# Two transformer blocks on one core: more expert buffers, and a second block that starts on unnormalised rows

## What was changed

Four things are done. (1) Experts 2 and 3 of the odd quads' first halves get the buffers `up_odd_c` and `up_odd_d`, and the loads are put in another order. (2) The second block's projection is cut into other units. The first two (`vvf`, `qka`) work on transposed rows that have the gains but not the norm's scale (`raw_hi`, `raw_lo`); the scale is multiplied into their results, and into the rows for the later units (`renorm`), on sums that GpSimd makes after the first unit has been evacuated. GpSimd alone splits the first unit, in place, from a stage of its own. (3) The sums of the two token tiles are finished one after the other. (4) In both attentions the transposes of head h-1 stand ahead of the logits of head h.

```diff
     for h in range(HEADS + 1):
+        if h >= 1:
+            at("pt", h - 1)
         if h < HEADS:
             at("qk", h)
-        if h >= 1:
-            at("pt", h - 1)
...
-    steps.append({"op": "between"})
-    steps.append({"op": "norm", "i": 2})
-    steps.extend(unit("kvc", 0, [0, 1], 2))
-    at("cum")
...
-    steps.extend(unit("qka", 0, [0, 1]))
-    steps.extend(unit("vaqb", 0, [0, 1]))
-    gates = unit("kbvb", 0, [0, 1]) + unit("qc", 0, [0, 1], 2 * KT)
+    steps.append({"op": "norm", "i": 2})
+    steps.append({"op": "between"})
+    steps.extend(unit("vvf", 0, [0, 1], 3))
+    fills = unit("qka", 0, [0, 1])
+    steps.append(fills[0])
+    at("rrow")
+    steps.append({"op": "renorm"})
+    steps.append(fills[1])
+    fills = unit("kbvb", 0, [0, 1])
+    steps.append(fills[0])
+    at("cum")
+    steps.append(fills[1])
...
+    gates = unit("qbkc", 0, [0, 1], 2) + unit("qc", 0, [0, 1], 2 * KT)
...
+        up_odd_c = at_kib("up_odd_c", 96, [P, KT // 2, UNIT])
+        up_odd_d = at_kib("up_odd_d", 152, [P, KT // 2, UNIT])
+        first_stage = at_kib("first_stage", 80, [P, KT * UNIT])
+        raw_hi = at_kib("raw_hi", 144, [P, KT, S], r32)
+        raw_lo = at_kib("raw_lo", 152, [P, KT, S], r32)
...
         def expert_up(p, half, j):
-            return up_odd[:, j, :, :] if (p, half) == (1, 0) and j < 2 else moe_up[half][:, j, :, :]
+            if (p, half) == (1, 0):
+                return up_odd[:, j, :, :] if j < 2 else (up_odd_c, up_odd_d)[j - 2][:, :, :]
+            return moe_up[half][:, j, :, :]
...
                 with eng.Fori(0, QUADS // 2 - 1) as i:
                     for p in range(2):
-                        load_later_ups(i * 2 + 1 + p, 1 - p, i * 2 + 1 + p + it0)
+                        eng.wait_ge(up_a, i * 2 + 1 + p + it0)
+                        load_up(i * 2 + 2 + p, p, 0)
+                        eng.wait_ge(up_full, i * 2 + 1 + p + it0)
+                        load_up(i * 2 + 1 + p, 1 - p, 1)
                         eng.wait_ge(down_b, i * 2 + 1 + p + it0)
                         load_down(i * 2 + 2 + p, p)
-                        if p == 1:
-                            load_up(i * 2 + 3, 1, 0, low)
...
+            eng.wait_ge(norm_tr, 8)
+            load_up(1, 1, 0, range(2, 3))
             eng.wait_ge(pj_full, where["router", 0] + 1)
+            load_up(1, 1, 0, range(3, 4))
             load_down(1, 1, high)
             load_rest(0)
...
-                for half in range(2):
-                    eng.wait_ge((y_a, y_b)[half], it + 2)
-                    for t in range(NT):
+                for t in range(NT):
+                    for half in range(2):
+                        if t == 0:
+                            eng.wait_ge((y_a, y_b)[half], it + 2)
                         last = mm(ps[:, 4 + 2 * t + half, :], spread[:, t * P:(t + 1) * P],
...
-                last.then_inc(scattered, 1)
+                    last.then_inc((scat0, scattered)[t], 1)
...
-                for t in range(NT):
-                    ts(xs_tok[:, t, :], h_tok[:, t, :], rstd2[:, t:t + 1], None, ALU.mult).then_inc(xs_ready, 1)
+                eng.sem_inc(rstd2_ready, 1)
+                step(ts(scale_q, rstd2, SCALE2, None, ALU.mult))
+                eng.wait_ge(norm_tr, 12)
...
+            def renorm():
+                wait_read(eng, "at", "rrow", 0)
+                part = lambda x, c: x[:, 2 * c:2 * c + 2, :]
+                def scale(c):
+                    eng.wait_ge(xn_sum, c + 1)
+                    tt(part(merged, c), part(merged, c), r_row[:, :].unsqueeze(1).broadcast_to([P, 2, S]), ALU.mult).then_inc(xn_mul, 1)
+                scale(0)
+                for c in range(4):
+                    if c < 3:
+                        scale(c + 1)
+                    eng.wait_ge(xn_act, c + 1)
+                    tt(part(x_lo, c), part(merged, c), part(x_hi, c).bitcast(fp32), ALU.subtract).then_inc(xn_lo, 1)
...
                 elif s["op"] == "between":
...
+                    wait_read(eng, "pj", "vvf", 1)
+                    for c in range(4):
+                        part = slice(2 * c, 2 * c + 2)
+                        eng.tensor_tensor(merged[:, part, :], raw_hi[:, part, :].bitcast(fp32), raw_lo[:, part, :].bitcast(fp32),
+                                          ALU.add).then_inc(xn_sum, 1)
```

More of the change, by code:

```diff
@@ L171, in schedule @@
     steps.append({"op": "moe"})
-    steps.append({"op": "between"})
-    steps.append({"op": "norm", "i": 2})
-    units_one = len(units)
-    steps.extend(unit("kvc", 0, [0, 1], 2))
+    units_one = len(units)
+    for half in range(2):
+        steps.append({"op": "split", "unit": units_one, "half": half})
+    for half in range(2):
+        steps.append({"op": "split", "unit": units_one + 1, "half": half})
+    steps.append({"op": "norm", "i": 2})
+    steps.append({"op": "between"})
+    steps.extend(unit("vvf", 0, [0, 1], 3))
[6 more added lines that the diff above has]
+    steps.append(fills[0])
     at("cum")
+    steps.append(fills[1])
     for h in range(HEADS_B):
         at("cumrow", h)
-    steps.extend(unit("qka", 0, [0, 1]))
-    steps.extend(unit("vaqb", 0, [0, 1]))
-    gates = unit("kbvb", 0, [0, 1]) + unit("qc", 0, [0, 1], 2 * KT)
+    gates = unit("qbkc", 0, [0, 1], 2) + unit("qc", 0, [0, 1], 2 * KT)
     for g in range(3):
@@ L206, in schedule @@
     for s in steps:
[L207 to L210, removed]
+        n = s.get("unit") if s["op"] == "pj" else None
+        if n is not None and n + 1 not in (units_one, units_one + 1, len(units)):
             if s["first"]:
@@ L237, in schedule @@
             u = units[s["unit"]]
-            s["pool"] = s["half"] == 1 and (u["name"], u["i"]) in POOL_SPLITS
+            s["pool"] = u["name"] == "vvf" or s["half"] == 1 and (u["name"], u["i"]) in POOL_SPLITS
     return units, units_one, steps, counts, where
@@ L353, in two_blocks @@
         wi = cell(NT * IDX_HEADS).rearrange("p (t h) -> p t h", t=NT)
-        ss, ms, rstd, nwt, half_neg, ss_g, rstd2 = [cell(NT) for _ in range(7)]
+        ss, ms, rstd, nwt, half_neg, ss_g, rstd2, scale_q = [cell(NT) for _ in range(8)]
         freq, sinks, b_f = cell(2), cell(8), cell(4)
@@ L481, in staged, with split_pair, ff_pair, hi_count @@
         def staged(n):
+            if n == units_one:
+                return first_stage[:, :]
             return stage[:, units[n]["stage"], :]
+        def split_pair(n):
+            if n < units_one:
+                return w_hi[:, n % STAGES, :], w_lo[:, n % STAGES, :]
+            return ff_pair(n % STAGES)
+        def ff_pair(slot):
+            return (w_lo[:, 0, :], w_lo[:, 1, :]) if slot == 0 else (w_hi[:, 1, :], w_hi[:, 0, :])
+        def hi_count(n, half):
+            return 2 * n + half + 1 - (2 if n > units_one else 0)
         def staged3(n, cols=UNIT):
             return staged(n)[:, 0:KT * cols].rearrange("p (k c) -> p k c", c=cols)
-        def parts(n, cols=UNIT):
-            return [w[:, n % STAGES, 0:KT * UNIT // cols * cols].rearrange("p (k c) -> p k c", c=cols) for w in (w_hi, w_lo)]
+        def parts(pair, cols=UNIT):
+            return [w[:, 0:KT * UNIT // cols * cols].rearrange("p (k c) -> p k c", c=cols) for w in pair]
         def ff_stage(p):
@@ L499, in ff_down_pair @@
                 return down_hi9[:, :], down_lo9[:, :]
-            return w_hi[:, 0, 0:2 * D], w_lo[:, 0, 0:2 * D]
+            return tuple(x[:, 0:2 * D] for x in ff_pair(0))
         def ff_down_stage(p):
@@ L555, in load @@
                     eng.dma_start(staged3(n), w[:, :, i * UNIT:(i + 1) * UNIT]).then_inc(full, 16)
[L556 to L561, removed]
+                elif name == "vvf":
+                    dst = staged3(n, WIDTH[name])
+                    eng.dma_start(dst[:, :, 0:256], w_in2[:, :, VA0:VA0 + 256]).then_inc(first_in, 16)
+                    eng.dma_start(dst[:, :, 256:384], w_in2[:, :, VC0:VC0 + 128]).then_inc(first_in, 16)
+                    eng.dma_start(dst[:, :, 384:388], w_in2[:, :, FB0:FB0 + 4]).then_inc(first_in, 16)
+                elif name == "qbkc":
+                    dst = staged3(n, WIDTH[name])
+                    eng.dma_start(dst[:, :, 0:256], w_in2[:, :, QB0:QB0 + 256]).then_inc(full, 16)
+                    eng.dma_start(dst[:, :, 256:384], w_in2[:, :, KC0:KC0 + 128]).then_inc(full, 16)
+                elif name in ("qka", "kbvb"):
+                    c = {"qka": 0, "kbvb": 1024}[name]
                     eng.dma_start(staged3(n), w_in2[:, :, c:c + UNIT]).then_inc(full, 16)
@@ L622, in load_up @@
                     src = w_up[half][:, e, :, :].rearrange("p e k n -> p (e k n)")
-                    eng.dma_start(expert_up(p, half, j).rearrange("p k n -> p (k n)"), src).then_inc(moe_in[4 if (p, half) == (1, 0) and j < 2 else half], 16)
+                    eng.dma_start(expert_up(p, half, j).rearrange("p k n -> p (k n)"), src).then_inc(moe_in[4 if (p, half) == (1, 0) else half], 16)
             def load_down(q, p, experts=range(QUAD)):
```

(111 more changed lines are left out.)

94 lines of the change are left out of this document (56 added, 38 removed).

## The computation

```python
# end of block one: 2 of 32 experts for each token
hdn = lax.ragged_dot(xs, w_e_in, group_sizes)      # 1024 -> 512 in each expert
act = jax.nn.silu(gate_h) * up_h
ys = lax.ragged_dot(act, w_e_out, group_sizes)     # 256 -> 1024
h = h + zeros.at[tok_sorted].add(ys * gates)
x = rms_norm(h, norm_f_g)
# head of block two
hn = rmsnorm(x, ln1)
proj = hn @ w_in    # qa ka va | qb kb vb fb | qc kc vc | ga gb gc
o_a = moba_attention(qa, ka, va)         # 4 heads of width 64
o_b = forgetting_attention(qb, kb, vb, fb + b_f)   # 4 heads
o_c = sliding_window_sink_attention(qc, kc, vc)    # 8 heads, 2 of k and v
```

## Baseline

| what | before |
|---|---|
| time, median of 3 | 981.58 us (981.45 to 986.12) |
| profiled execution | 983.36 us, span 981.6 us |
| PE, DVE, ACT, POOL busy | 88%, 51%, 40%, 8% |
| HBM read | 215.44 MB, 221 GB/s over the span; 422 GB/s in 340 to 520 us |
| PE waits for expert weights | 44.3 us in 12 waits |
| granted clock, 548 to 552, 552 to 572, 572 to 576, 576 to 580 us | 0.70, 0.50, 0.82, 1.00 |

### One profiled run, no edit

One profiled execution on the slowest core, in us unless ns is written; L12 is line 12 of the kernel. 1 busy time (PEld: TensorE's weight loads), 2 busy tenths in 40 slices (PEclk: granted clock), 3 DMA queues, 4 the chain that ended last, 5 costly groups with the idle time before them and its releaser, 6 DMA issues.

```text
span 981.6 us, 14775 instructions
## 1 busy us (share of the span) xinstructions
PE 865.4 (88%) x5993; PEld 716.8 (73%) x5993; DVE 503.7 (51%) x781; ACT 388.2 (40%) x523; POOL 81.4 (8%) x105
## 2 busy tenths in 40 slices
PE   4899998999996896668666699999989999999996
PEld 4899798999984441333312499988878799999995
DVE  5798667645655210111100644455557557666674
ACT  5333544464322111111111625545552356656462
POOL 1122001120000000000000000211115000000000
PEclk9999999899998898898888689999999999999998
DMA  6755463244569699999999736443352827564711
GB/s 205 258 184 196 147 233 112 87 172 172 172 252 424 279 423 422 422 422 422 422 421 353 135 122 161 162 140 118 118 141 86 288 81 254 170 214 139 242 47 43
DMA packets 93875, 217.50 MB, mean 222 GB/s; under 512 B 16455, under 2 KB 43973, under 8 KB 81537
## 3 DMA queue, kind: packets, MB, share of 16 engines
q1 hardware_dynamic: 93137, 215.32, 60.8%
q10 hardware_dynamic: 576, 1.18, 0.4%
q0 software_dynamic: 112, 0.30, 0.3%
HBM read 215.44 MB, written 1.34 MB: 221 GB/s over the span
## 4 chain that ended last, share of the span: by engine, by line
PE 63%; DMA 16%; DVE 10%; ACT 4%; issue 3%; SPq 3%; POOL 0%; DVEq 0%; ACTq 0%
PE ps L742 15%; PE ps L744 15%; PE ps L743 14%; DMA moe_ring<-in_w_expert_in 14%; PE ps L1045 6%; PE ps L979 5%; DVE w_lo L1408 3%; ACT w_hi L1130 1%; DMA stage<-in_w_in 1%; PE ps L904 1%; PE ps L958 1%; DMA stage_b<-in_w_up 1%; PE ps L889 1%; SPq L623 1%; PE ps L994 1%
## 5 line engine op out<-in xcount | busy, mean ns | idle before, releaser
L742 PE MATMUL ps<-x_hi,w_hi 128*128 128x256 f32 x1008 | 290.8, 288 | 6.3 <-DVE w_lo L1408 4.3
L743 PE MATMUL ps<-x_lo,w_hi 128*128 128x256 f32 x1008 | 287.8, 285 | 0.0
L744 PE MATMUL ps<-x_hi,w_lo 128*128 128x256 f32 x1008 | 287.7, 285 | 0.0
L742 PEld LDWEIGHTS ps<-x_hi,w_hi 128*128 128x128 f32 x1008 | 196.3, 195 | 9.2 <-DVE w_lo L1408 5.7
L743 PEld LDWEIGHTS ps<-x_lo,w_hi 128*128 128x128 f32 x1008 | 196.1, 195 | 0.3
L744 PEld LDWEIGHTS ps<-x_hi,w_lo 128*128 128x128 f32 x1008 | 195.9, 194 | 0.0
L1408 DVE TENSOR_TENSOR w_lo<-stage,w_hi 128x2048 fp32r<-128x2048 f32 (+2 forms) x72 | 162.1, 2291 | 56.1 <-ACT w_hi L1130 54.4
L1130 ACT ACTIVATE w_hi<-stage 128x2048 fp32r<-128x2048 f32 (+2 forms) x74 | 133.1, 1849 | 63.1 <-PE ps L744 55.8
L979 PE MATMUL ps<-moe_ring,qk 128*32 128x512 f32 x448 | 72.5, 739 | 41.4 <-DMA moe_ring<-in_w_expert_in 41.4
L979 PEld LDWEIGHTS ps<-moe_ring,qk 128*32 128x32 f32 x448 | 17.2, 131 | 82.5 <-DMA moe_ring<-in_w_expert_in 47.9
L742 PE MATMUL ps<-w_hi,x_hi 128*128 128x512 f32 (+2 forms) x176 | 66.5, 378 | 3.4 <-DVE x_lo L1415 1.8
(11 more groups left out here) (306 smaller groups left out, 1412.1 us busy)
## 6 DMA issues: line engine op xcount, KB each, us to landing
moe_ring<-in_w_expert_in SPq DMA_DIRECT2D x56, 1024.0 KB, 18.6
stage<-in_w_in SPq DMA_DIRECT2D x24, 2048.0 KB, 7.9
moe_ring<-in_w_expert_out SPq DMA_DIRECT2D x16, 1024.0 KB, 21.3
stage_b<-in_w_up SPq DMA_DIRECT2D x12, 1024.0 KB, 8.0
stage<-in_w_down SPq DMA_DIRECT2D x11, 1024.0 KB, 5.2
stage<-in_w_up SPq DMA_DIRECT2D x10, 1024.0 KB, 9.2
up_odd<-in_w_expert_in SPq DMA_DIRECT2D x8, 1024.0 KB, 26.9
down_odd_a<-in_w_expert_out SPq DMA_DIRECT2D x8, 1024.0 KB, 21.8
```

What stands on the lines that cost most here:

```text
L742: mm(out, still[0], moving[0], start=first, stop=False)
L743: mm(out, still[0], moving[1], start=False, stop=False)
L744: return mm(out, still[1], moving[0], start=False, stop=last)
```

## On the chip

The edit hardly moved the run time (-0.36%).

The changed kernel takes 979.32 us (median of 11, 977.86 to 981.43), the kernel before 982.42 us (11 executions, 981.23 to 986.14): a ratio of 0.9964, 95% interval 0.9951 to 0.9976. It is 0.36% faster; the forecast was 964 us.

A forecast was written before the change was run, and what follows sets the result against it. The prediction took the experts to be bound by the weight stream at 422 GB/s, with TensorE idling at the block boundary. Its terms, 5.0 + 9.2 + 2.7 + 2 - 1.5 = 17.4 us saved, gave 964 us, range 957 to 973.

The forecast's parts named there:

- More expert buffers fill the hole in the weight stream: In the experts, 2.1 MB more weights land before the stream's idle stretch, so the experts end 5.0 us earlier.
- The projection starts 9.2 us sooner after the last sums: At the block boundary, without the norm's scale in between, the first projection starts near 550.1 us: 9.2 us saved.
- Wider matmuls: 132-column matmuls at the head go and 388-column ones take work from 256-column ones: about 2.7 us saved.
- a clock that might hold: A shorter boundary idle may keep up the clock, then at 0.50 to about 572 us: at most some 6, counted 2.
- Heads and held sums: In the heads the softmax has one logits time (0.85 us) less; this and the held sums cost 1.5 us.
- The way to the other side: Each of 24 heads loses a logits time, 20 us; clock and column gains fail: about 988 us; slower by over 0.5%: 0.03.

## Looking back

### Why the prediction was wrong

The change made the kernel 0.36% faster (979.32 us, ratio 0.9964, interval 0.9951 to 0.9976), and 964 us was forecast. The main cause is that the gain at the block boundary, 15.2 us in its trace and 12.0 to 13.6 us in those of six kernels with the same code up to there, was mostly given back in the sixteen heads of the second block. They take 136.0 us instead of 128.3, although 24 matmuls (2.9 us) moved out of them into the stretch ahead; at equal work they lose some 10.6 us, where 1.5 us had been counted. Two losses of about the same size make up most of it. One is the new order, transposes of head h-1 ahead of the logits of head h: with the old order alone put back in those heads, the kernel took 974.67 us (0.9917, 0.9897 to 0.9937) and the heads 131.8 us. The other is a hole in the second head, whose fill had been cut to half: with those 24 matmuls computed twice, the heads took 133.5 us with 2.9 us more work in them, and the kernel 977.79 us.

Term by term, as the prediction put it:

- **More expert buffers fill the hole in the weight stream: 5.0 us. Right.** The DMA share in 320 to 340 us rose from 0.63 to 0.89, 5.2 us of transfers; the last expert weights land 4.8 us earlier (526.1 against 530.9 us), and the last expert sums are there 5.8 us earlier (540.48 against 546.29). TensorE's last wait for weights now ends at 506.1 us; behind it its own work sets the end of the experts.
- **The projection starts 9.2 us sooner after the last sums. Right.** 3.6 us lie between the last scaling's start and the first projection, where there were 13.0. GpSimd's splits did fit, as was expected.
- **Wider matmuls 2.7 us, and 2 us of a clock that might hold: too high.** The clock did hold across the boundary (1.00 where it had been 0.50 until 572 us). But TensorE then ran ahead of VectorE: it waited 4.4 us for the rescaled rows at 564.7 us, and after that wait the clock fell to 0.50. From the first projection to the first logits it is 42.1 us, as before, with 2.9 us more work in it, so some 3.0 of the 4.7 us came. The forecast had no term for VectorE's queue: two pieces of a weight split (5.6 us together) and the rescaling stand in one line there. With the third unit fed from unscaled rows, the wait only moved to another result behind the rescaling in the same queue (4.7 us) and the time stayed at 979.7 us; with the sums taken from GpSimd and given to VectorE the waits were 3.5 us and the time 980.0 us.
- **Heads and held sums cost 1.5 us: this is the step that failed.** The prediction read "the heads wait almost nowhere" (in the kernel before, one wait of 0.8 us for the normalised rows and 1.8 us of waits before the values) as room to spare. A wait row says only what was waited for; it does not say how close the softmax was. The old order gave the softmax the next head's logits as cover. Without them the transposes wait 7.2 us for normalised rows, 3.6 of them in the hole of the second head, and a head without any wait takes 8.06 us instead of 7.87.
- **The size of the fills was put at nothing.** The recut units put a fill of 24 matmuls instead of 48 into the second head's slot, where VectorE's 4.5 us weight split stands ahead of the softmax. That made a hole of 3.6 us, and the clock fell to half behind it. With the 24 matmuls run twice, the heads took 2.5 us less, although 2.9 us of work was added: the hole cost some 5 us. With the old order alone it stayed (3.5 us).
- **The stretch after the heads was put at nothing too.** It takes 52.8 us instead of 50.6, and the clock, which stayed at 1.00 there before, fell to 0.57 in 724 to 728 us.
- **The way to the other side** was named rightly in kind (each head loses cover), but at 20 us for 24 heads. In the second block's sixteen the order cost 4.7 us; the first block's eight have it too, and its router starts only 0.3 us later (310.56 against 310.24 us).

With the old order, the full fill and the sums on VectorE together the kernel took 969.64 us (0.9855, 0.9816 to 0.9894), the heads 129.2 us and the stretch after them 50.9 us. So most of the boundary's gain was there to be kept. For the 5.6 us that are still missing to 964 two things are in sight, and no run removed them: the waits for the late rows with their fall of the clock (2.8 us of waits, clock 0.64 and 0.51 after them) and the 2.9 us of needless matmuls. Why the clock fell after the last head in the changed kernel and with each single edit, and not with all three, was not settled: the idle time there looks much the same.

### What to carry to other kernels

A stretch without waits isn't a stretch with slack: before an order is changed, measure on the trace how long before its use each result was there, and read it at the slots with the least filler and the longest foreign instruction in the queue. When work is recut into other units, check the size of the piece that covers each latency. And a gain at one place makes the engine arrive earlier at the next: look there for the queue that becomes the limit, since here moving one result out of its way only moved the wait. When work moves from one stretch to another, compare the stretches at equal work.

### What the runs showed of the hardware

A wait of some 4 us on TensorE cost more than itself: after the waits at 564.7 us (4.4 us) and 598.7 us (3.6 us) the granted clock fell to 0.50 (1.2 GHz), and 17 matmuls ran in 604 to 608 us where 25 ran in the same window with the hole filled, although the engine stood still for part of it there. Filling the hole with useless matmuls was cheaper than the hole: the heads took 133.5 us with them and 136.0 us without.

VectorE slows down beside GpSimd: while GpSimd added pairs of 128x512 tiles (2.5 us each), a multiplication of VectorE of that size took 1.72 us, and 0.68 us as soon as the adds were over. This agrees with the Trainium skill, "SBUF — State Buffer", section "Who interferes with whom", by which a VectorE instruction with two SBUF inputs contends with a GpSimd instruction that reads SBUF. Giving the adds to VectorE brought the short times back and no time of the kernel, since VectorE then did the adds itself.
